# Taking a block's expert sums out of PSUM through two buffers, in a streaming encoder step with PEER experts

## What was changed

For a prompt block `take_sums` now copies each bank of `acc` whole, in the order of lanes it has, into the tile `xc` and the first 128 columns of each head of `vt`, and signals `s_acc_out` after these two copies. The eleven copies that put the quarters in place now read those buffers: those of quarters 0 and 2 stand at tick LAG of the next block, those of quarter 1 at LAG + 1, those of quarter 3 at LAG + 2. The squares move from LAG + 1 to LAG + 3 and VectorE's `finish` from LAG + 3 to LAG + 5. Behind the last block all follow one another directly. The pass for the sample tokens keeps its four copies from PSUM.

```diff
--- before.py
+++ after.py
@@ -160,6 +160,7 @@
         ba, bx, lam, mnorm, convb = (slice(FT * a, FT * a + FT) for a in range(5))
         nmix = slice(5 * FT, 5 * FT + CM)
         wq_buf = [qk, t34]
+        sums_lo, sums_hi = xc[:, :, :], vt[:, :, 0:HEAD]
         q2 = G
         kflat = kw[:, :, :].rearrange("p h d -> p (h d)")
 
@@ -244,6 +245,7 @@
         s_wv, s_vsum, s_acc0 = sem("s_wv"), sem("s_vsum"), sem("s_acc0")
         s_idx_ps, s_idxv, s_coef_ps, s_coefv, s_takes = sem("s_idx_ps"), sem("s_idxv"), sem("s_coef_ps"), sem("s_coefv"), sem("s_takes")
         s_acc_out, s_rstd_y, s_y = sem("s_acc_out"), sem("s_rstd_y"), sem("s_y")
+        s_placed = sem("s_placed")
 
         s_xn, s_xt_ps, s_xt = sem("s_xn"), sem("s_xt_ps"), sem("s_xt")
         s_xl_ps, s_xl, s_xc = sem("s_xl_ps"), sem("s_xl"), sem("s_xc")
@@ -1394,21 +1396,31 @@
                 if b is None:
                     for k in range(GROUPS):
                         last = a(y[:, quarter_of(k)], acc[lanes(0, k), quarter_of(k)], ACT.Copy)
-                else:
-                    a(y[:, quarter_of(0)], acc[:, quarter_of(0)], ACT.Copy)
-                    for to, of in ((0, 64), (64, 0)):
-                        a(y[to:to + 64, quarter_of(2)], acc[of:of + 64, quarter_of(2)], ACT.Copy)
-                    for k in (1, 3):
-                        for g in range(GROUPS):
-                            last = a(y[SAMPLE * g:SAMPLE * g + SAMPLE, quarter_of(k)], acc[lanes(g, k), quarter_of(k)], ACT.Copy)
-                last.then_inc(s_acc_out, 1)
+                    last.then_inc(s_acc_out, 1)
+                    act.wait_ge(s_acc_out, streams_before(b) + 1)
+                    return
+                a(sums_lo, acc[:, 0:512].rearrange("p (f t) -> p f t", f=FT), ACT.Copy)
+                a(sums_hi, acc[:, 512:1024].rearrange("p (f t) -> p f t", f=FT), ACT.Copy).then_inc(s_acc_out, 1)
+
+            def place_sums(b, quarters):
+
+                act.wait_ge(s_acc_out, streams_before(b) + 1)
+                y4 = xn.rearrange("p (k f t) -> p k f t", k=GROUPS, f=2)
+                for k in quarters:
+                    sums = (sums_lo, sums_hi)[k // 2][:, 2 * (k % 2):2 * (k % 2) + 2, :]
+                    rows_at_once = {0: P, 2: 2 * SAMPLE, 1: SAMPLE, 3: SAMPLE}[k]
+                    for to in range(0, P, rows_at_once):
+                        of = to ^ SAMPLE * k
+                        last = a(y4[to:to + rows_at_once, k, :, :], sums[of:of + rows_at_once, :, :], ACT.Copy)
+                last.then_inc(s_placed, 1)
 
             def square_sums(b):
 
                 n = n_experts(b)
                 y = xn[0:n, :]
                 junk = xc[:, :, :].rearrange("p f t -> p (f t)")[0:n, :]
-                act.wait_ge(s_acc_out, streams_before(b) + 1)
+                if b is not None:
+                    act.wait_ge(s_placed, 3 * b + 3)
                 link(a(junk, y[:, 0:512], ACT.Square, accum_out=stat[0:n, 8:9]))
                 link(a(junk, y[:, 512:1024], ACT.Square, accum_out=stat[0:n, 7:8]))
                 link(a(stat[0:n, 6:7], stat[0:n, 7:8], ACT.Identity, bias=stat[0:n, 8:9]))
@@ -1419,7 +1431,9 @@
                 done = b - 1 if b else None
                 if tick == LAG:
                     restart()
-                if tick == LAG + 1:
+                if done is not None and tick - LAG in range(3):
+                    place_sums(done, ((0, 2), (1,), (3,))[tick - LAG])
+                if tick == LAG + 3:
                     square_sums(done)
 
             def beside(b, tick, more):
@@ -1504,6 +1518,8 @@
                 if tick == 1:
                     spread_coef(b, PEER_HEADS - 1, tick)
             take_sums(b)
+            for quarters in ((0, 2), (1,), (3,)):
+                place_sums(b, quarters)
             square_sums(b)
 
 
@@ -1988,7 +2004,7 @@
             for b in range(BLOCKS - 1):
                 restart()
                 for tick in range(LAG, BLOCK_TICKS):
-                    if tick == LAG + 3:
+                    if tick == LAG + 5:
                         finish(b - 1 if b else None)
                     dots_of(b, tick)
                     if tick % TOPK == 0:
```

## The program it belongs to

```python
def block(xb):                      # 128 tokens, D = 1024
    qh = (xb @ wq).reshape(128, 8, 2, 128)
    s1 = einsum('thd,nd->thn', qh[:, :, 0], keys1)
    s2 = einsum('thd,nd->thn', qh[:, :, 1], keys2)
    ...                             # top 16 of each, top 16 of their sums
    e = i1[ci // 16] * 128 + i2[ci % 16]
    act = gelu(einsum('td,thkd->thk', xb, u_tab[e])) * softmax(sc)
    return einsum('thk,thkd->td', act, v_tab[e])
h = h + mixer(rmsnorm(h, norm_mix))
h = h + peer(rmsnorm(h, norm_ffn))
y = rmsnorm(h, norm_final)
```

## The kernel as it stood

| | before |
|---|---|
| median of 3 runs | 3113.05 us (3110.23 to 3117.99) |
| profiled execution | 3118.42 us |
| its span in the trace | 3116.6 us |
| DMA, mean rate over the span | 389 GB/s |
| PE busy | 2235.7 us (72%) |
| VectorE busy | 2181.6 us (70%) |
| GpSimd busy | 2019.7 us (65%) |
| ScalarE busy | 704.1 us (23%) |
| chain that ended last, by engine | DMA 34%, PE 25%, DVE 18%, issue 12%, POOL 8%, ACT 3% |

### One profiled run, no edit

How to read it: one execution, slowest core, us unless ns; L and a number is a source line. 1 busy time by engine, 2 the same in 40 slices (tenths; PEclk the granted TensorE clock), 3 DMA queues, 4 the chain that set the end, 5 groups by cost and what they waited for, 6 DMA issues and landing times.

```text
span 3116.6 us, 47814 instructions
## 1 busy us (share of the span) xinstructions
PE 2235.7 (72%) x16302; PEld 1300.7 (42%) x16302; DVE 2181.6 (70%) x5587; ACT 704.1 (23%) x2567; POOL 2019.7 (65%) x2133
## 2 busy tenths in 40 slices
PE   7983687767876688767876687767876687766444
PEld 4561453345533464345534364345534363333111
DVE  2447887687757877688757877688757877688453
ACT  3211232112311232112311232112311232121112
POOL 0016677766776677766776667766776677766775
PEclk9995788767987688767977788767977788876555
DMA  7058999999999999999999999999999999999998
GB/s 262 8 186 330 419 412 418 419 417 388 401 418 419 419 397 415 419 419 399 411 419 419 413 390 418 419 419 401 409 418 419 414 398 415 418 418 396 420 419 354
DMA packets 340304, 1213.28 MB, mean 389 GB/s; under 512 B 41096, under 2 KB 41744, under 8 KB 340064
## 3 DMA queue, kind: packets, MB, share of 16 engines
q0 software_dynamic: 304128, 1107.43, 88.0%
q1 hardware_dynamic: 35936, 102.80, 8.5%
HBM read 1205.21 MB, written 4.87 MB: 388 GB/s over the span
## 4 chain that ended last, share of the span: by engine, by line
DMA 34%; PE 25%; DVE 18%; issue 12%; POOL 8%; ACT 3%; POOLq 0%; SPq 0%; DVEq 0%; ACTq 0%
DMA ring<-peer_v,idxv 23%; PE bank L536 16%; DMA ring<-peer_u,idx 9%; POOL ring L512 8%; PE acc L536 8%; DVE ring L1915 8%; PE xcur L536 1%; ACT xn L1062 1%; DVE kw L1559 1%; DVE topi L1561 1%; DMA ring<-peer_v,idx 1%; DVE tops L1560 1%; DVE tops L1558 1%; DVE topi L1562 1%; DVE xc L1638 1%
## 5 line engine op out<-in xcount | busy, mean ns | idle before, releaser
L1915 DVE SCALAR_TENSOR_TENSOR ring<-ring,xcur 128x1024 f32<-128x1024 f32 x1056 | 1282.6, 1218 | 570.2 <-DMA ring<-peer_u,idx 553.8
L512 POOL DMA_INDIRECT ring<-peer_u,idx x1056 | 1011.5, 958 | 660.0 <-issue 477.5
L536 PE MATMUL acc<-ring,wv 128*32 128x256 f32 x8448 | 844.7, 484 | 805.8 <-DMA ring<-peer_v,idxv 623.6
L512 POOL DMA_INDIRECT ring<-peer_v,idxv x1024 | 974.3, 951 | 403.9 <-issue 242.8
L536 PEld LDWEIGHTS acc<-ring,wv 128*32 128x32 f32 x8448 | 199.7, 121 | 1278.2 <-DMA ring<-peer_v,idxv 960.5
L536 PE MATMUL bank<-xT,win 128*128 128x128 f32 (+1 forms) x2304 | 329.4, 303 | 3.9 <-ACT xT L1062 2.6
L536 PEld LDWEIGHTS bank<-xT,win 128*128 128x128 f32 (+1 forms) x2304 | 296.5, 201 | 64.9 <-issue 53.8
L1062 ACT ACTIVATE wv<-rep,coefv 128x32 f32<-128x32 f32 x1024 | 258.6, 312 | 50.5 <-PE acc L536 48.7
L536 PEld LDWEIGHTS bank<-xT,qk 128*128 128x128 f32 x1024 | 202.8, 304 | 49.0 <-issue 49.0
L536 PE MATMUL bank<-xT,qk 128*128 128x128 f32 x1024 | 217.9, 399 | 0.0
L536 PE MATMUL bank<-win,xT 128*128 128x512 f32 x256 | 147.6, 706 | 0.0
(11 more groups left out here) (327 smaller groups left out, 2262.9 us busy)
## 6 DMA issues: line engine op xcount, KB each, us to landing
qk<-wq SPq DMA_DIRECT2D x64, 512.0 KB, 6.7
t<-wq SPq DMA_DIRECT2D x64, 512.0 KB
ring<-peer_u,idx POOLq DMA_INDIRECT x1056
ring<-peer_v,idxv POOLq DMA_INDIRECT x1024
win<-w_in SPq DMA_DIRECT2D x6, 2048.0 KB, 13.2
ring<-wq SPq DMA_DIRECT2D x16, 512.0 KB, 4.7
xn<-x_prompt SPq DMA_DIRECT2D x8, 512.0 KB
wout<-w_out SPq DMA_DIRECT2D x1, 4096.0 KB, 20.2
```

Of the source, the lines that this page charges most:

```text
L512: pool.indirect_dma_start(out=ring[:, slot, :], out_offset=None, in_=(peer_u, peer_v)[which], in_offset=bass.IndirectOffsetOnAxis(ap=rows_ ...
L536: return nc.tensor.matmul(out, lhsT, rhs, start=start, stop=stop)
L1915: stt(row, row, 1.0, xcur[:, :], ALU.mult, ALU.mult, accum_out=dots[:, column(b, e):column(b, e) + 1]).then_inc(s_dot, 1)
```

## Measured

New time over old: 1.0039, so close to no change.

| | before | after |
|---|---|---|
| median | 3111.55 us (3110.06 to 3117.99, 6 runs) | 3124.44 us (3119.93 to 3128.58, 6 runs) |
| ratio to before | | 1.0039, 95% interval 1.0026 to 1.0052 |
| profiled execution, span | 3118.42, 3116.6 us | 3120.51, 3118.7 us |
| TensorE's scores waiting for ScalarE's copy G, 300 to 3100 us | 7.9 us | 48.1 us |
| VectorE's selection waiting for the scores, the same stretch | 52.3 us | 87.5 us |

The change makes the kernel slower by 0.39%, about 12 us (3111.55 x 0.0039). The profiled execution of before was slower than all six that the median is taken from, and that of after was the second fastest of its six, so the two traces lie only 2.1 us apart. They are compared here stretch by stretch, and times by the medians.

What follows compares the result with a forecast made beforehand. The prediction took the stream of gathered rows to bound the kernel, with DMA queues already full. Only the last block's two bank copies would show: 3113.05 + 1.3 = 3114.4 us, range 3108 to 3121.

Steps and rivals of the forecast that it cites:

- the tail: After the last block's last sum: two added bank copies cost 1.2 to 1.3 us, with the eleven copies still following.
- the saved 3 us are hidden behind the spread: At a block's end: acc frees near 2449.2, but the next first sum stays at 2453.54, after TensorE's coefficient spread and wv.
- Sums two to four: In the next block: they find ScalarE's wv later by one to three short copies, about 0.4 to 1.2 us.
- the ring: Ten rows, claimed to absorb the 0.4 to 1.2 us by which wv comes later for sums two to four.
- a mean DMA share of 1.02 over a whole block: From 2406 to 2757 us, at 412 GB/s: read as the queues being already full.
- The later store and load: Behind each block: store and next x load about 5.3 us later; ScalarE waits about 5 us, nothing should follow.
- The way to a slower time that the prediction named: Late x load stalls ScalarE, starves sums and drains the ring: 3 us at seven boundaries, about 3135 us; slower had chance 0.09.

## Afterwards

### Why the prediction was wrong

It forecast 3114.4 us and no change; measured were 3124.44 us, slower by 0.39% (0.26 to 0.52%).

The main cause of the measured outcome: the change puts three copies (1.24 us) on ScalarE ahead of the copy G of a head's query. TensorE needs G for the scores that stand in its program before the second sum, and at each of the seven block boundaries it waits 1.29 us for the first G, where it waited for none before. With only these three copies moved behind G, to the next tick, the kernel took 3113.82 us beside 3113.27 of the kernel before (ratio 1.0003, 0.9993 to 1.0013): the loss is gone except for the tail. With all eleven copies (4.7 us) ahead of G the wait was 4.72 us in the block read and the kernel took 3147.35 us, 34 us more than before.

Point by point:

- "the saved 3 us are hidden behind the spread" was right in the main. In the block that it read, the first sum starts 1.2 us after the spread of coefficients ends, before and after the change. In three of the other blocks of before it was 1.5 to 1.8 us, as ScalarE was late with `wv`, and in the mean of seven the first sum now comes 0.4 us earlier behind the first copy. With the placing copies left out behind seven blocks the kernel was still not faster (ratio 1.0003).
- "Sums two to four find wv later by one to three short copies, about 0.4 to 1.2 us, and the ring's ten rows absorb that" is the step that failed. It followed `wv` alone. The instruction that counts is G, between two `wv` writes on ScalarE, with the scores between two sums on TensorE. And the ring did not absorb the wait: GpSimd's longest waits for a slot behind the block that was read grew from 0.97 to 2.12 us (slots that TensorE frees) and from 1.76 to 2.94 us (slots that VectorE frees), and the DMA share fell to 0.94 in the four microseconds from 2474. Over the seven boundaries the rate from 16 to 40 us behind the first copy out of `acc` fell from 412 to 387 GB/s; with the three copies moved behind G it is 414. An estimate from these rates, 24 us x (1 - 387/414) x 7, is 11 us, about the size of the loss behind the blocks. The prediction read a mean DMA share of 1.02 over a whole block as a proof that queues stay full; the block still shows 1.02 after the change, with that hole in it.
- The lower clock added to the delay. Behind the 1.29 us without work TensorE's sixteen query matmuls ran at a granted clock of 0.50, that is 1.2 GHz, in 3.78 to 3.79 us in all seven blocks; before, the sixteen took 2.5 to 3.8 us, 3.2 us in the mean. So the second scores of the boundary came 14.4 us behind the first copy out of `acc` instead of 12.8, although the first sum came 0.4 us earlier (5.4 instead of 5.8 us; means of seven blocks each).
- The later store and load cost nothing by themselves, as the prediction said. With only the scaling by VectorE (`finish`, with the store and load behind it) moved two ticks back the ratio was 0.9998, with only the store and load held until then 1.0000. ScalarE waited 1.66 us for the load in the block read, where 5 us were expected.
- The tail was right in kind: 1.3 us predicted, 1.6 us measured. The two bank copies take 1.1 us, and the eleven copies take 4.7 us from SBUF where they took 4.3 us from PSUM.
- The way to a slower time that the prediction named (the load of x holding ScalarE, 3135 us) was not the one that came about.

Open is how the loss behind the blocks, about 10.5 us, is made up. Three copies of the same size added ahead of G in the kernel before, with nothing of the change, cost 5 us (ratio 1.0016, 1.0006 to 1.0025), and with the scaling by VectorE also moved two ticks back 6 us (1.0019, 1.0006 to 1.0032). Moving the three copies in the changed kernel gives back all of it. So the three copies are what the loss hangs on; what makes them cost about twice as much there is not shown, and the intervals are wide enough that a part of the difference may be none. The traces point at the later scaling as the partner. About 27 us behind the first copy TensorE needs a second G, which stands on ScalarE behind an instruction that waits for VectorE, and VectorE is late by the late scores and by its scaling (1.28 us), which the change moved into that stretch. Summed over the seven boundaries this second wait is 31.2 us in the changed kernel and nothing before. It is 7.4 us with the three copies alone in the kernel before, 4.9 us with the later scaling alone, and 24.7 us with both. How much of these waits is lost time the runs do not show.

### What to carry to other kernels

Before work is inserted into an engine's program, list all that stands behind it up to the next idle time and ask for each item who waits for it; the item that a neighbour needs soonest may be a small copy of another task. Put bulk copies where the consumer is busy with something long (here three copies moved behind G, to run beside sixteen matmuls, made 10 us of difference), not where the data first becomes ready. A mean DMA share of 1.02 over 351 us does not say that a delay of one microsecond is free.

### What the runs showed of the hardware

A ScalarE copy of 32 x 256 elements costs as much as one of 128 x 256: four took 1.69 us, 0.42 us each, and the single one 0.40 to 0.42 us, so the eleven copies are paid by their number and not by their lanes. The same eleven took 4.26 us with PSUM as the source and 4.7 us with SBUF. A bank of 128 x 512 left PSUM in 0.60 us.

TensorE's sixteen 128 x 128 matmuls took 3.78 us at a granted clock of 0.50 (1.2 GHz) and 2.05 us at 1.00 (2.4 GHz). In the change an idle time of 1.29 us ahead of the scores, itself behind a short sum, was followed by the lower clock (0.50) through all sixteen in each of seven blocks. Such a wait alone does not decide it. In the kernel before, sixteen took 3.78 us in one block with no wait for G, and with three copies added to the kernel before, a wait of 1.18 us was followed by 2.79 us.
